# Reordering the decay chain, the removal keys and the gate products in the two RWKV layers of a twelve-part network

## The diff under test

- ACT: the tanh and the rounding of the small decay product come before the last mix quarter of the value input, no longer after it and after the norm's logarithm and exponential. DVE makes their low part before that quarter's low part.
- ACT: the norm's logarithm and exponential, with a load of their table ahead of them, move to the end of step `m == 3` of the value loop. PE spreads the norm after unit 14 (before: 13), and DVE makes the removal keys at steps 4 and 5 (before: 3 and 4).
- PE: the first value unit (9) waits for its mix quarter by quarter.
- PE: the gate products go in pairs of tiles, so that the products with 32 rows of two tiles stand side by side.

```diff
-            mixed(3)
-            one(9, 8, 3)
+            pe.wait_ge(s["proj_evac"], L["proj"] + 5)
+            w9, x9, o9 = split_of(9), x_split[0], B[4][:, 0:S]
+            for p in range(4):
+                pe.wait_ge(s["xm_ready"], 24 * r + 12 + p + 1)
+                for k in (2 * p, 2 * p + 1):
+                    ks = slice(k * P, (k + 1) * P)
+                    mm(o9, w9[:, 0, ks], x9[:, 0, k, :], start=(k == 0), stop=False)
+                    mm(o9, w9[:, 0, ks], x9[:, 1, k, :], start=False, stop=False)
+                    last = mm(o9, w9[:, 1, ks], x9[:, 0, k, :], start=False, stop=(k == KT - 1))
+            last.then_inc(s["a_used"], 1)
...
-                if m == 3:
+                if m == 4:
                     pe.wait_ge(s["kk_inv"], r + 1)
                     pe.wait_ge(s["lora2_ready"], 8 * r + 8)
                     for n in range(KT):
...
+            def first_rows(n, start):
+                return three(B[n % 2][:, 0:S], g2a, slice(0, P), slice(n * P, (n + 1) * P), work_r[:, 4, :],
+                             work_r[:, 5, :], start=start, stop=not start)
...
+            for n in range(0, KT, 2):
+                gate_free(n)
+                first_rows(n, True)
+                if n == 0:
+                    split_of(25)
+                receptance_piece(n)
+                last_rows(n, False).then_inc(s["gate_mm"], 1)
+                gate_free(n + 1)
+                last_rows(n + 1, True)
+                last = first_rows(n + 1, False)
...
+                last = receptance_piece(n + 1)
...
-            for p in range(4):
+            for p in range(3):
                 xm_hi(3, p)
-            act.wait_ge(s["kk_std"], r + 1)
-            step.did(A(kk_sums, kk_sums, ACT.Ln))
-            step.settle()
-            A(kk_sums, kk_sums, ACT.Exp, scale=-0.5).then_inc(s["kk_inv"], 1)
             act.wait_ge(s["lora1_mm"], r + 1)
             step.did(A(work[0:64, 4, :], B[0][0:64, 0:S], ACT.Tanh))
             act.wait_ge(s["a_used"], u + 9)
             step.did(A(work[64:128, 4, :], B[1][64:128, 0:S], ACT.Copy))
             step.settle()
             A(work_r[:, 7, :], work[:, 4, :], ACT.Copy).then_inc(s["lora1_hi"], 1)
+            xm_hi(3, 3)
...
                 evac(10 + m, 8 + m, 16 + m)
+                if m == 3:
+                    root_table()
+                    act.wait_ge(s["kk_std"], r + 1)
+                    step.did(A(kk_sums, kk_sums, ACT.Ln))
+                    step.settle()
+                    A(kk_sums, kk_sums, ACT.Exp, scale=-0.5).then_inc(s["kk_inv"], 1)
...
+                if p == 4:
+                    dve.wait_ge(s["lora1_hi"], r + 1)
+                    v.tensor_tensor(work_r[:, 4, :], work[:, 4, :], work_r[:, 7, :].bitcast(f32), ALU.subtract)\
+                        .then_inc(s["lora1_ready"], 1)
                 mixed_low(3, p - 1)
-            dve.wait_ge(s["lora1_hi"], r + 1)
-            v.tensor_tensor(work_r[:, 4, :], work[:, 4, :], work_r[:, 7, :].bitcast(f32), ALU.subtract)\
-                .then_inc(s["lora1_ready"], 1)
...
-                if m in (3, 4):
-                    for n in range(4 * m - 12, 4 * m - 8):
+                if m in (4, 5):
+                    for n in range(4 * m - 16, 4 * m - 12):
                         removal_key(n)
-                if m == 5 and j:
+                if m == 6 and j:
                     for n in range(4, 8):
                         running(n)
```

More of the change, by code:

```diff
@@ L470, in rwkv_pe, with gate_free, last_rows, receptance_piece @@
             pe.wait_ge(s["gate_in"], r + 1)
-            def gate_of(n):
-                p, c = n % 2, slice(n * P, (n + 1) * P)
+            def gate_free(n):
                 if n >= 2:
                     pe.wait_ge(s["gate_ready"], 8 * r + n - 1)
-                three(B[p][:, 0:S], g2a, slice(0, P), c, work_r[:, 4, :], work_r[:, 5, :], stop=False)
-                last = three(B[p][:, 0:S], g2v2, slice(0, 32), c, work_r[:, 7, :], work_r[:, 6, :], start=False)
-                if L["idx"]:
-                    last = three(B[2 + p][:, 0:S], g2v2, slice(32, 64), c, work_r[:, 7, :], work_r[:, 6, :])
-                if n < 7:
+            def first_rows(n, start):
+                return three(B[n % 2][:, 0:S], g2a, slice(0, P), slice(n * P, (n + 1) * P), work_r[:, 4, :],
+                             work_r[:, 5, :], start=start, stop=not start)
+            def last_rows(n, start):
+                c = slice(n * P, (n + 1) * P)
+                last = three(B[n % 2][:, 0:S], g2v2, slice(0, 32), c, work_r[:, 7, :], work_r[:, 6, :], start=start,
+                             stop=not start)
+                if L["idx"]:
+                    last = three(B[2 + n % 2][:, 0:S], g2v2, slice(32, 64), c, work_r[:, 7, :], work_r[:, 6, :])
+                return last
+            def receptance_piece(n):
+                r3, o, ks = w_split[:, (u + 25) % 4, :, :], B[7][:, 0:S], slice(n * P, (n + 1) * P)
+                mm(o, r3[:, 0, ks], x_split[2][:, 0, n, :], start=(n == 0), stop=False)
+                mm(o, r3[:, 0, ks], x_split[2][:, 1, n, :], start=False, stop=False)
+                return mm(o, r3[:, 1, ks], x_split[2][:, 0, n, :], start=False, stop=(n == KT - 1))
+            pe.wait_ge(s["proj_evac"], L["proj"] + 16)
+            for n in range(0, KT, 2):
[8 more added lines that the diff above has]
+                last = first_rows(n + 1, False)
+                if n + 1 < 7:
                     last.then_inc(s["gate_mm"], 1)
```

## What the kernel has to compute

```python
xm = h[:, :, None, :] + (shifted - h)[:, :, None, :] * mix      # six mixes of h
r, k, v = rkv[:, :, 0], rkv[:, :, 1], rkv[:, :, 2]              # three 1024x1024 products
logw = -jax.nn.softplus(-(w0 + jnp.tanh(xw @ w1) @ w2)) - 0.5   # w1: 1024x64, w2: 64x1024
decay = jnp.exp(-jnp.exp(logw))
a = jax.nn.sigmoid(a0 + (xa @ a1) @ a2)
g = jax.nn.sigmoid(xg @ g1) @ g2                                # g1: 1024x160
kk = heads(k * k_k)
kk = kk * lax.rsqrt(jnp.maximum(jnp.sum(kk * kk, axis=-1, keepdims=True), 1e-24))
...
```

## Where the time went without the edit

| what | value |
|---|---|
| profiled execution | 2234.73 us, span 2232.7 us |
| PE busy | 2150.7 us (96%) |
| DVE busy | 1540.5 us (69%) |
| ACT busy | 1209.3 us (54%) |
| PE idle in the first RWKV layer, 44 to 110 us | 2.3 for `h_split` (L1187), 0.5 for `w_split` (L2523), 0.3 for `qkv` (L938) |
| the same in the second, 1155 to 1226 us | 2.1, 0.5 and 0.4 |
| first RWKV layer: unit 18 starts on PE | 84.03 us |

### Its profile

One profiled execution on the slowest core, in us unless ns is written; L12 is line 12 of the kernel. 1 busy time (PEld: TensorE's weight loads), 2 busy tenths in 40 slices (PEclk: granted clock), 3 DMA queues, 4 the chain that ended last, 5 costly groups with the idle time before them and its releaser, 6 DMA issues.

```text
span 2232.7 us, 52641 instructions
## 1 busy us (share of the span) xinstructions
PE 2150.7 (96%) x21484; PEld 2062.9 (92%) x21484; DVE 1540.5 (69%) x2375; ACT 1209.3 (54%) x2070; POOL 36.1 (2%) x51
## 2 busy tenths in 40 slices
PE   6998999999999989999989989999999999999998
PEld 6987999999999989899989879999898999888998
DVE  7774655665756688665589646656877777877776
ACT  6855544555544457644468455445775445775443
POOL 0000000000000010000000000000100000100000
PEclk9999999999999999999999999999999999999999
DMA  6410555344555434465434105554434554434553
GB/s 212 152 31 22 190 189 190 138 142 127 185 186 183 148 105 124 132 215 172 160 108 148 32 22 194 188 192 152 125 117 156 190 192 155 133 114 161 177 192 110
DMA packets 88423, 327.01 MB, mean 146 GB/s; under 512 B 9808, under 2 KB 9936, under 8 KB 87632
## 3 DMA queue, kind: packets, MB, share of 16 engines
q1 hardware_dynamic: 87984, 322.72, 44.3%
q0 software_dynamic: 288, 2.10, 0.3%
HBM read 323.73 MB, written 1.05 MB: 145 GB/s over the span
## 4 chain that ended last, share of the span: by engine, by line
PE 81%; DVE 11%; ACT 6%; issue 2%; DMA 0%; SPq 0%; DVEq 0%; ACTq 0%
PE banks L2332 15%; PE banks L2333 15%; PE banks L2334 15%; PE banks L2354 5%; PE banks L2355 5%; PE banks L2356 5%; DVE w_split L2523 3%; ACT w_split L2417 1%; PE banks L1745 1%; DVE work L1180 1%; PE banks L1747 1%; PE banks L1746 1%; PE banks L1684 1%; PE banks L1712 1%; PE banks L600 1%
## 5 line engine op out<-in xcount | busy, mean ns | idle before, releaser
L2332 PE MATMUL banks<-h_split,w_split 128*128 128x256 f32 x3144 | 904.0, 288 | 16.4 <-DVE h_split L2556 7.2
L2333 PE MATMUL banks<-h_split,w_split 128*128 128x256 f32 x3144 | 889.8, 283 | 0.0
L2334 PE MATMUL banks<-h_split,w_split 128*128 128x256 f32 x3144 | 889.3, 283 | 0.0
L2523 DVE TENSOR_TENSOR w_split<-ring_a,w_split 128x1024 fp32r<-128x1024 f32 x474 | 568.0, 1224 | 167.5 <-ACT w_split L2417 165.9
L2332 PEld LDWEIGHTS banks<-h_split,w_split 128*128 128x128 f32 x3144 | 597.7, 190 | 28.5 <-DVE h_split L2556 11.3
L2333 PEld LDWEIGHTS banks<-h_split,w_split 128*128 128x128 f32 x3144 | 592.8, 189 | 1.4
L2334 PEld LDWEIGHTS banks<-h_split,w_split 128*128 128x128 f32 x3144 | 592.5, 188 | 0.0
L2417 ACT ACTIVATE w_split<-ring_a 128x1024 fp32r<-128x1024 f32 x474 | 483.0, 1049 | 44.6 <-PE banks L777 20.7
L2354 PE MATMUL banks<-act_split,d_split 128*128 128x256 f32 x1008 | 285.3, 283 | 3.8 <-DVE act_last L2617 2.4
L2355 PE MATMUL banks<-act_split,d_split 128*128 128x256 f32 x1008 | 285.1, 283 | 0.0
L2356 PE MATMUL banks<-act_split,d_split 128*128 128x256 f32 x1008 | 285.0, 283 | 0.0
(11 more groups left out here) (294 smaller groups left out, 3056.0 us busy)
## 6 DMA issues: line engine op xcount, KB each, us to landing
ring_a<-wa SPq DMA_DIRECT2D x474, 512.0 KB, 4.2
ring_d<-wd SPq DMA_DIRECT2D x132, 512.0 KB, 4.4
tab_sb<-tab SPq DMA_DIRECT2D x1, 2448.0 KB, 13.4
hT<-na POOLq DMA_DIRECT2D x2, 1024.0 KB, 5.2
xT<-x SPq DMA_DIRECT2D x1, 1024.0 KB, 5.0
out<-xT SPq DMA_DIRECT2D x1, 1024.0 KB, 3.9
vec_sb<-vec SPq DMA_DIRECT2D x1, 288.0 KB, 5.0
tab_sb<-tab SPq DMA_DIRECT2D x1, 65.0 KB, 4.7
```

The lines of the kernel that those rows point to most:

```text
L2332: mm(dst, w[:, 0, ks], x[:, 0, k, :], start=(k == 0), stop=False)
L2333: mm(dst, w[:, 0, ks], x[:, 1, k, :], start=False, stop=False)
L2334: last = mm(dst, w[:, 1, ks], x[:, 0, k, :], start=False, stop=(k == KT - 1))
L2523: v.tensor_tensor(w_split[:, u % 4, 1, :], ring_a[:, u % 4, :], w_split[:, u % 4, 0, :].bitcast(f32), ALU.subtract).then_inc(s["w_lo"], 1)
```

## Timing with the edit

The kernel needs nearly the same time, 0.15% more.

The kernel with the change takes 2239.16 us (2237.67 to 2242.71, 14 runs) against 2236.23 us (2234.15 to 2240.22, 14 runs) for the kernel before on the same chips: a ratio of 1.0015, 95% interval 1.0008 to 1.0022. It is slower by some 2.9 us by the medians (3.4 by the ratio, which is not formed from the medians), clear of noise but within 0.2%.

What follows compares the result with a forecast made beforehand. PE was taken to bound both RWKV layers. Per layer, 2.4 us later at unit 18 less 1.4 us saved at the gates, over two layers, made 2.0 us slower: 2238.9 us, range 2231.5 to 2244.

Steps and rivals of the forecast that it cites:

- the early part: Unit 9 and its tanh chain: unit 9 ends near 55.0 us, not 57.7; value units' ACT and DVE chain about 2.7 us sooner.
- The stall: PE before the spread: `kk_inv` at 75.0 us, about 4.3 us stall, 1.6 by clock drop; unit 18 2.4 us later per layer.
- The clock's share: Spread and three units after PE's stall: a clock drop like that at 53 us, costing 1.6 us.
- The gate products: Gate pairs: changes between 128 and 32 rows halved, eight fewer near 0.19 us each, giving 1.4 us per layer.
- The sum: Both RWKV layers: 2 x (2.4 - 1.4) = 2.0 us slower.
- The strongest case for the other side: Norm in time or clock stays up, early gain survives: 2230 us; chance of faster by over 0.2% was 0.16.

## Looking back

### Why the prediction was right

The prediction was that the change makes the kernel slightly slower, by 2 us, because a late norm gives back more than the early part brings. The measured loss is 2.9 us (2236.23 to 2239.16), and the cause is the one named. That the time itself came out so near (2238.9 predicted) is in part luck: the kernel before measured 0.7 us less than the 2236.93 us the forecast was added to.

**Main cause.** The logarithm and exponential of the removal keys' norm were moved on ScalarE behind its copy of unit 13, with a table load (1.28 us) ahead of them. TensorE, which needs the result to spread the norm over the partitions after the value unit 14, runs some 4 us ahead of ScalarE there. It has unit 14 done near 70.9 us and stands 4.25 us before it can spread the norm at 75.12. The granted clock then reads 0.66 from 75.1 to 80.0 us, and the spread takes 2.09 us and not 1.15. With the norm put back ahead of the tanh, and the spread and keys back in their places, but all else of the change kept, the wait is gone and the kernel takes 2232.28 us, 0.9984 of before (0.9975 to 0.9993) where the whole change takes 1.0015 (1.0008 to 1.0022). With the norm as late but the spread after unit 15, so that TensorE has 2.9 us more work to do first, the wait is 1.36 us, the clock stays up and the time is 2235.95 us (0.9995, 0.9986 to 1.0004). The wait and the clock behind it are thus half of the loss or more. What is left against the kernel with the early norm shows at unit 18, the first product behind the value units: it starts at 83.74 us and not at 82.83, held for 1.38 us by removal keys that VectorE makes later.

**The early part.** The prediction had the first value unit ending near 55.0 us and not 57.7, and ScalarE's and VectorE's chain some 2.7 us sooner. The decay product behind that unit starts at 55.10 us, and ScalarE's copy of unit 13 at 72.10 where it was 74.85. The unit waits 0.62 us in the middle, where it had waited 2.29 us ahead of it; the clock stays at 1.00, where it had read 0.62.

**The stall.** Predicted: norm at 75.0 us, a wait of about 4.3 us, 1.6 us more by the clock, unit 18 at 86.4. Measured: 75.12, 4.25, and 86.44, where it was 84.03 before. The clock's share was measured by filling the wait with products of no use: unit 18 then starts at 84.95, 1.49 us earlier.

**The gate products.** This is the term that was mis-sized. It took 1.4 us per layer as saved, from eight fewer changes between products of 128 and of 32 rows at 0.19 us each (which makes 1.5). The stretch did shrink by 1.61 us in the first layer (11.69 to 10.08). The Trainium skill, "TensorEngine Tiling (Array Packing)", section Key Properties, says that a change of tiling mode drains TensorE; the trace agrees in so far as a change costs time, with 0.20 us from one product to the next at a change and 0.12 without. But behind the gates VectorE and ScalarE set the pace: the second receptance unit behind them (unit 27) waits for the low part of its weights 0.69 us and not 0.33 in the first layer, 1.27 and not 0.23 in the second. In the first layer VectorE itself waits 3.60 us for ScalarE (112.12 us) shortly before. In the second layer VectorE works without a pause from its first value gate (1218.82 us) to that low part (1229.56), 10.7 us as against 10.9 before (1215.86 to 1226.76), so gate products that end earlier bring that low part hardly any sooner. With the pairs alone the kernel took 2235.36 us, 0.9993 of before (0.9984 to 1.0003), which can't be told from nothing. The sum left out that wait.

**The sum.** First layer: 2.41 later at unit 18, 1.61 back at the gates, 0.36 lost again at unit 27, near the 1.08 us read there. Second layer: the gate products start 3.30 us later than before (1216.48 and 1213.18) and unit 27 2.79 later, so 0.5 came back there and not 1.4; the layer adds 1.71 us. Together 2.8 us against the 2.0 forecast, and the miss is in the main the gate term of the second layer. The strongest case for the other side, a norm in time and an early gain that survives, at 2230 us, did not happen in the change, but it is close to what the kernel with the norm put back does (2232.28 us).

### What to carry to other kernels

Before moving a small producer later in an engine's list, compare where that engine and its consumer stand at that point: here ScalarE copied unit 13 some 4 us after TensorE had finished it, so a norm that "comes one unit later, and is used one unit later" was 4.25 us late. When a bottleneck engine's stretch is shortened, look for the next wait behind it first; 1.6 us saved at the gates left 0.5 us or less where VectorE had no pause. Settle each part of a bundled change by itself: the late norm here lost more than the other parts gained, and without it the bundle is 0.16% faster than the kernel before instead of 0.15% slower.

### What was not expected

- In the run with the gate pairs alone, unit 9 (the first value unit) waited 1.40 us rather than 2.29 and showed no slow clock, because TensorE came to it 1.1 us later in that execution; still unit 18 started no earlier (84.30 us, before 84.03), since TensorE waited 1.3 us more for ScalarE and VectorE in between. Read from these two executions, the slow clock at unit 9 thus cost the kernel before next to nothing: it fell into time in which TensorE would have waited further on.
- With the spread one unit later, waits of 1.36 and 1.38 us left the granted clock at 1.00; in the kernel before it read 0.62 after a wait of 2.29 us, and with the change 0.66 after 4.25 us. With the norm put back, a wait of 2.03 us in the middle of the second layer's unit 9 left the clock at 1.00 (1164 to 1168 us), while with the gate pairs alone it read 0.62 after 2.12 us ahead of that unit (1165.2 to 1169.7 us).
- 32 products added in each RWKV layer, in time in which TensorE stood idle, did not make the kernel faster (2239.56 us) although they kept the clock up. In the execution profiled, 2.6 us of waits without a visible cause stand between 110 and 215 us, against 0.6 us in the kernel before; why is open.
